# All cached key pages asked for by the SP queue instead of by SP and the scalar engine's queue in turn

## What was changed

The test that gave the scalar engine the odd units from the fourth on is now always false. SP asks for all 32 units in order; the scalar engine's loop over units does nothing.

```diff
         def by_act(u):
 
-            return u >= RING and u % 2 == 1
+            return False
```

## What the kernel has to compute

```python
def gather_past(pool, page_table):
    g = pool[page_table]
    return g.reshape((g.shape[0], g.shape[1] * g.shape[2]) + g.shape[3:])
...
    s = jnp.einsum('bthd,bld->bthl', iq.astype(f32), kidx.astype(f32))        # indexer, mixer A
...
    logits = jnp.einsum('btjgd,btnjd->btjgn', qg, k_sel.astype(f32)) * (HEAD_DIM ** -0.5)
...
    z = jnp.einsum('bthd,blhd->bhtl', q.astype(f32), k.astype(f32)) * (HEAD_DIM ** -0.5)   # mixer B
```

## The kernel as it stood

| what | before |
|---|---|
| time, median of 3 runs | 2830.25 us (2829.61 to 2830.66) |
| the profiled execution: its time, its span | 2827.99 us, 2826.3 us |
| busy share PE / DVE / ACT / POOL | 86% / 46% / 36% / 11% |
| scoring of keys, 130 to 140 us: PE busy, granted clock, DMA | 5.80 of 10 us, 0.83, 0.81 busy, 240 GB/s |
| scoring of keys, 150 to 160 us: PE busy, granted clock, DMA | 6.29 of 10 us, 0.83, 0.86 busy, 273 GB/s |
| key pages: SP queue, scalar engine's queue | 72 at a median of 3.5 us to landing, 56 at 4.0 us |

### Profiler output for the unedited kernel

One profiled execution on the slowest core, in us unless ns is written; L12 is line 12 of the kernel. 1 busy time (PEld: TensorE's weight loads), 2 busy tenths in 40 slices (PEclk: granted clock), 3 DMA queues, 4 the chain that ended last, 5 costly groups with the idle time before them and its releaser, 6 DMA issues. The chain is left out here.

```text
span 2826.3 us, 41242 instructions
## 1 busy us (share of the span) xinstructions
PE 2417.6 (86%) x16296; PEld 2079.1 (74%) x16296; DVE 1293.8 (46%) x2065; ACT 1018.3 (36%) x1534; POOL 300.7 (11%) x318
## 2 busy tenths in 40 slices
PE   6879769997789889999887897699878897999996
PEld 5659557675557789999885785676756576999895
DVE  3329224222666466563342473233236665666623
ACT  3123233333334345552230223333334333555521
POOL 0003111331110000000000131112312000000000
PEclk9989875998989899999999897769989898999998
DMA  4352540222116122222315435211211251222221
GB/s 152 124 190 88 157 126 30 68 74 65 34 41 196 60 68 90 91 96 81 107 53 176 146 97 177 93 34 57 82 46 53 63 171 45 90 90 90 91 83 60
DMA packets 111827, 263.99 MB, mean 93 GB/s; under 512 B 13458, under 2 KB 47250, under 8 KB 110738
## 3 DMA queue, kind: packets, MB, share of 16 engines
q1 hardware_dynamic: 99074, 238.25, 26.6%
q10 hardware_dynamic: 12560, 23.11, 2.5%
HBM read 233.71 MB, written 27.59 MB: 92 GB/s over the span
## 5 line engine op out<-in xcount | busy, mean ns | idle before, releaser
L515 PE MATMUL PS<-XH,WH 128*128 128x260 f32 x2592 | 540.5, 290 | 43.9 <-DVE XL L1360 34.4
L1036 ACT ACTIVATE WH<-R 128x1024 fp32r<-128x1024 f32 x270 | 285.9, 1059 | 720.3 <-PE PS L515 566.8
L515 PE MATMUL PS<-XL,WH 128*128 128x260 f32 x2592 | 529.0, 286 | 5.3 <-issue 5.3
L515 PE MATMUL PS<-XH,WL 128*128 128x260 f32 x2592 | 528.4, 286 | 0.0
L1384 DVE TENSOR_TENSOR WL<-R,WH 128x1024 fp32r<-128x1024 f32 x176 | 215.8, 1226 | 548.5 <-ACT WH L1036 548.1
L515 PEld LDWEIGHTS PS<-XH,WH 128*128 128x128 f32 x2592 | 408.8, 193 | 52.4 <-issue 41.9
L515 PEld LDWEIGHTS PS<-XL,WH 128*128 128x128 f32 x2592 | 406.8, 192 | 5.7 <-issue 5.7
L515 PEld LDWEIGHTS PS<-XH,WL 128*128 128x128 f32 x2592 | 406.2, 192 | 0.0
L602 PE MATMUL PS<-XH,WH 128*128 128x260 f32 x1024 | 323.3, 316 | 13.9 <-ACT RB L1054 10.1
L1760 POOL TENSOR_TENSOR WL<-R,WH 128x1024 fp32r<-128x1024 f32 x94 | 224.6, 2390 | 893.2 <-ACT WH L1036 892.7
L602 PE MATMUL PS<-XL,WH 128*128 128x260 f32 x1024 | 307.8, 301 | 0.0
(11 more groups left out here) (319 smaller groups left out, 3197.1 us busy)
## 6 DMA issues: line engine op xcount, KB each, us to landing
R<-w_up SPq DMA_DIRECT2D x88, 512.0 KB, 3.3
R<-w_gate SPq DMA_DIRECT2D x64, 512.0 KB, 3.8
R<-w_proj SPq DMA_DIRECT2D x58, 512.0 KB, 3.3
R<-w_down SPq DMA_DIRECT2D x44, 512.0 KB, 3.3
R<-k_c SPq DMA_DIRECT2D x72, 256.0 KB, 3.5
GATES<-RB SPq DMA_DIRECT2D x128, 130.0 KB, 3.8
S<-GATES SPq DMA_DIRECT2D x64, 260.0 KB, 2.7
R<-k_c ACTq DMA_DIRECT2D x56, 256.0 KB, 4.0
```

The source lines that it names most:

```text
L515: i = mm(PS[:, bank + a, 0:HALF], p[:, w, k * 128:(k + 1) * 128], x[:, a * HALF:(a + 1) * HALF], start=first and p is WH and x is hi, stop ...
L1036: do(A(WH[:, half(l, m), :], slot(l, SPLIT[m]), ACT.Copy), w_hi)
```

## Forecast, written ahead of the run

The prediction took SP's asking for pages, 1.10 us each, to become the pace of scoring: 15 us later requests minus 4 us returned made 11 us, giving 2841 us, range 2834 to 2847, with 82% for slower by over 0.2%.

## Timing with the edit

The edit cost 0.55% of the run time.

The changed kernel takes 2843.39 us (median of 5 runs, 2842.86 to 2852.92), the kernel before 2829.61 us in the same comparison (5 runs, 2828.08 to 2830.66): a ratio of 1.0055, with a 95% interval of 1.0043 to 1.0068. It is slower by 13.8 us, and the profiled executions, with spans of 2841.4 and 2826.3 us, differ by 15.1 us.

What follows compares the result with a forecast made beforehand.

Steps and rivals of the forecast that it cites:

- The price of a page: SP's page requests in the scoring stage: 1.10 us a page, 60.5 us for 55 steps, last pages 15 us later in all.
- The shrinking slot waits: SP's waits for free slots during scoring, 29.1 us in the first layer before the change, would mostly go.
- The path: Last page requests, 4.4 and 10.6 us later, delay the projections, since weight tiles behind them come from the same queue.
- The return at the end of the stage: Last page's request to the next weight tile's first split: 4 us instead of 5.8, 2 us back per layer.
- The sum: Over both layers' scoring stages: 15 us lost in requests minus 4 us returned, 11 us slower.
- The way to the other side: Scoring tail returns some 4 us a layer, TensorE's unmasked waits shrink: 2832 us, no measurable change; within 0.2% had 14%.

## Review

### Why the prediction was right, and where its terms were off

The prediction held: it forecast 2841 us and slower, and 2843.39 us were measured.

The main cause of the loss of 13.8 us is SP's serial work for each page. Before it sends a request, SP reads the page's number from the page table into a register; look-up and request together take it 1.12 us in the mean. While two engines shared this work, pages were asked for every 1.02 us in the first layer and every 0.91 us in the second, and in the first layer, from 121 to 178 us, SP waited 23.6 us for free slots. Alone it asks for 56 pages in 61.5 us and waits 0.5 us for slots meanwhile. That this is asking and not the moving of bytes by one queue is shown: with constant page numbers, so without the look-up (other pages, as many bytes), SP alone took 2812.26 us and both queues 2812.08 us. With half of the look-ups, the first page of each pair fetched twice, SP alone took 2820.96 us, and with every look-up made twice and the same pages fetched as in the changed kernel 2912.83 us in its one run. TensorE's clock is not the cause: the granted clock from 130 to 170 us was 0.83 before and 0.81 after, and TensorE can't have held back the requests, since SP waited only 0.5 us for the slots that TensorE frees.

The Trainium skill bears on this in "DMA: Bandwidth & Descriptors", section "Issuing engines are not separate DMA queues": transfers asked for by several engines run on the same 16 DMA engines, and asking from several saves only the sequencer's time to start them. The two times with constant numbers, 0.18 us apart with runs that spread over 7 and 10 us, agree. The same section of the Trainium skill adds that this time is "usually small relative to the DMA itself"; here it was not: 1.12 us of asking per page stood against the 0.79 us at which one queue moved the pages when nothing was looked up.

Point by point:

- The price of a page. Taken from the cached values, which SP asks for in the same way, it was 1.10 us. That was right: 52 of the first layer's 55 steps took 1.09 to 1.12 us, and three longer ones made the mean 1.12. Over 55 steps it made the first layer's requests 5.4 us longer (forecast 4.4) and the second layer's 11.9 us (forecast 10.6). The term was forecast as 15 us and measured as 17.3.
- The shrinking slot waits. The prediction said that they would mostly go; they fell from 23.6 to 0.5 us in the first layer. Both are counted from the first of the 56 requests on; the 29.1 us that the prediction named include 5.5 us ahead of it.
- The path. The prediction said that the delay counts in full because the weight tiles behind the pages come from the same queue. So it was: in both kernels and both layers the first of these tiles was asked for within 0.4 us of the last page, and with it the end of the stage moved, by 5.97 us in the first layer and 9.29 us in the second.
- The return at the end of the stage. It was forecast that the first split of the weight tile behind the pages would follow the last page's request 2 us sooner in each layer, 4 us in all. In the first layer the gap grew from 5.8 to 6.4 us, in the second it shrank from 7.2 to 4.6: 2.0 us together. This was the weakest step, an estimate with no row behind its 4 us per layer to the split, and the return was half of what it said. The difference lies mostly in how long the tile itself took: from its request to the split 5.8 us before and 6.0 after in the first layer, 7.0 and 4.3 in the second. Why the two layers differ was not tried.
- The sum. The stages lost 15.3 us where 11 were forecast, and the profiled executions differ by 15.1 us; the medians of the runs differ by 13.8. The two errors, 2.3 us too little for the requests and 2.0 too much for the return, point the same way, so by its terms the forecast was 4 us short. That the time came out only 2 us above it is in part chance: the profiled execution of the kernel before was 1.6 us faster than the median of its runs.
- The way to the other side, that evenly spaced pages land so much sooner that the tail pays for the loss. Pages did land sooner, at a median of 2.9 us instead of 3.5 and 4.0. But here landing sooner did not help, because the next request wasn't out yet: TensorE's waits for pages grew, from 31.8 to 42.1 us on the weight loads in the first layer's stage.

### What to carry to other kernels

Price a queue by the step between its requests where it waits for nothing, the register look-ups included, and compare that with the step at which the transfers run; the busy rows of the engines show none of it. In this kernel the second queue paid because asking was the longer of the two, and a cheaper request paid more: taking the look-ups away moved the time by 31 us with one queue, putting the second queue back by 14, and without look-ups the second queue showed no gain. When the waits of the asking engine for free buffers vanish after a change, take it as a sign that this engine has become the limit; adding to its work or taking from it, as here, tells.

### What the runs showed that was not expected

- The kernel with two queues was itself held back by the look-ups: without them it went from 2831.41 to 2812.08 us, and the DMA engines from a busy share of 0.79 to 0.86 between 140 and 160 us to 0.93 to 0.98. The slots it waited for were not the whole story of its pace. In the code the wait for a slot stands ahead of the look-up, so the look-up begins only when the slot is free and should delay the request even where slots set the pace. Whether reading the page numbers ahead of the wait would win these 19 us with the right pages was not tried.
- The look-up is dearer than its rows. Its three instructions last 268 + 152 + 18 = 438 ns, while one look-up less saved 0.57 us in the mean, or 0.65 where nothing held SP up (a step of 0.44 instead of 1.09), and one more cost 0.55. The Trainium skill gives a floor of about 600 ns for a `tensor_load` ("DMA: Bandwidth & Descriptors", section "Latency and other measured facts"); that is near the 0.55 to 0.65 us of the whole look-up, and over twice the 268 ns of the instruction itself.
- TensorE's granted clock differed with the supply of pages at the extremes. It was 0.83 from 120 to 170 us before and between 0.70 and 0.95 in the 10 us stretches of 130 to 170 us after; with constant page numbers it was 1.00 from 140 to 170 us, the level of 2.4 GHz, and with two look-ups a page 0.50, the level of 1.2 GHz, from 130 to 170 us, where TensorE stood waiting for pages most. What of the 69 us of that run is due to the clock was not separated.
